# Softmax denominators in a differential-attention stage: one query per partition, reciprocals spread by DMA, later closing of groups

**Profile.** The page is one execution under the profiler, slowest core; times in us unless marked ns, Lnnn a source line. Parts: engine busy times, 40 slices in busy tenths (PEclk is TensorE's granted clock), DMA queues, the critical chain, the costliest instruction groups (busy, mean ns, idle before and its releaser), DMA issues.

```text
span 2053.4 us, 40984 instructions; the slowest of 8 cores (2036.1 to 2053.4 us)
## 1 busy us (share of the span) xinstructions
PE 1763.6 (86%) x10572; PEld 980.8 (48%) x10572; DVE 1464.8 (71%) x2650; ACT 1407.1 (69%) x2478; POOL 345.1 (17%) x501
## 2 busy tenths in 40 slices
PE   3787887788888888788888888888887999999998
PEld 2566666555656757533332222222233555565554
DVE  3788877878787785423458787878755888687676
ACT  4877769687878687445679999999933544364343
POOL 2431222323333143200020000000001200010000
PEclk9799878999999989799989999999998999999999
DMA  8321010101010003253262000000079941251221
GB/s 193 52 73 63 11 53 12 53 9 55 1 53 2 22 1 60 41 108 89 62 102 46 1 1 2 1 1 1 8 204 231 190 133 62 80 122 62 93 86 60
DMA packets 67486, 128.41 MB, mean 63 GB/s; under 512 B 26306, under 2 KB 38594, under 8 KB 65220
## 3 DMA queue, kind: packets, MB, share of 16 engines
q1 hardware_dynamic: 42324, 86.43, 14.2%
q0 software_dynamic: 24944, 39.37, 11.4%
HBM read 110.57 MB, written 34.60 MB: 71 GB/s over the span
## 4 chain that ended last, share of the span: by engine, by line
PE 51%; DVE 14%; ACT 14%; issue 12%; DMA 6%; POOL 1%; SPq 1%; DVEq 1%; ACTq 0%; POOLq 0%
PE upps L1207 11%; PE downps L1219 7%; PE pO L1137 6%; PE slot L1116 4%; ACT PT L1480 4%; DVE acc L1603 4%; PE projps L848 3%; PE dfps L1055 3%; PE coreps L947 3%; PE coreps L953 3%; DMA xr<-xl 2%; DVE PaP L1781 2%; DMA turn_in<-kTd 1%; PE dfv L1076 1%; PE coreps L950 1%
## 5 line engine op out<-in xcount | busy, mean ns | idle before, releaser
L1480 ACT ACTIVATE PT<-slot 128x1024 bf16<-128x1024 f32 x368 | 343.4, 1049 | 8.8 <-PE slot L1116 4.5
L1532 ACT ACTIVATE uacc<-upps,pp_s 128x384 f32<-128x384 f32 (+1 forms) x264 | 164.3, 634 | 235.7 <-PE upps L1207 225.8
L1841 DVE SCALAR_TENSOR_TENSOR uacc<-upps,pp_s,uacc 128x384 f32<-128x384 f32 (+1 forms) x528 | 270.5, 569 | 20.7 <-ACT uacc L1532 20.4
L1137 PE MATMUL pO<-PT,Vd 128*128 128x512 bf16 (+3 forms) x832 | 244.0, 375 | 21.1 <-DVE raw L1793 19.6
L1603 DVE SCALAR_TENSOR_TENSOR acc<-stg,pp_s,acc 128x512 f32<-128x512 f32 (+1 forms) x252 | 221.3, 886 | 8.3
L848 PE MATMUL projps<-xnT,wbuf 128*128 128x512 bf16 (+2 forms) x832 | 209.4, 401 | 7.8 <-ACT rsb L1321 3.2
L1781 DVE TENSOR_TENSOR PaP<-PaP,PT 128x1024 bf16<-128x1024 bf16 x240 | 175.5, 731 | 21.6 <-ACT PT L1480 2.4
L1116 PE MATMUL slot<-qTd,kTd 64*128 64x512 bf16 (+3 forms) x832 | 159.7, 376 | 25.6 <-ACT PT L1480 23.6
L1219 PE MATMUL downps<-Wd,act 128*128 128x512 bf16 x704 | 155.8, 382 | 3.7 <-DVE act L1851 3.4
L1207 PE MATMUL upps<-hnT,wup 128*128 128x386 bf16 (+1 forms) x1056 | 155.7, 309 | 2.1 <-DVE uacc L1841 2.1
L1116 PEld LDWEIGHTS slot<-qTd,kTd 64*128 64x128 bf16 x832 | 47.3, 93 | 198.7 <-issue 197.2
(11 more groups left out here) (235 smaller groups left out, 3317.9 us busy)
## 6 DMA issues: line engine op xcount, KB each, us to landing
out<-ht SPq DMA_DIRECT2D x48, 512.0 KB, 5.2
ht<-out SPq DMA_DIRECT2D x32, 512.0 KB, 4.1
xt<-xl SPq DMA_DIRECT2D x21, 512.0 KB, 4.2
xs<-xnT SPq DMA_DIRECT2D x8, 1024.0 KB, 4.8
xr<-xl SPq DMA_DIRECT2D x16, 512.0 KB, 5.8
wbuf<-w_in POOLq DMA_DIRECT2D x56, 128.0 KB, 4.1
Wd<-w_down POOLq DMA_DIRECT2D x22, 256.0 KB, 13.5
wup<-w_up POOLq DMA_DIRECT2D x16, 352.0 KB, 36.1
```

The source lines that it names most:

```text
L1137: ins = P.matmul(pO[:, m * 512 + off:(m + 1) * 512], lhsT=Vd[:, kb * 512 + hp * 128:kb * 512 + (hp + 1) * 128], rhs=PT[p % NPT][:, m * 512 ...
L1480: A.activation(out=PT[p % NPT][:], in_=slot(("S", p))[:], func=AF.Exp, scale=0.125).then_inc(at_act.sem, 1)
L1532: A.activation(out=uacc[n % 3][w][:, 0:N], in_=up_ps[(2 * n + w) % 6][:, 2:N + 2], func=AF.Identity, scale=pp[:, wc + 2:wc + 3], bias=pp[: ...
L1841: V.scalar_tensor_tensor(out=uacc[n % 3][w][:, 0:N], in0=up_ps[(2 * n + w) % 6][:, j:j + N], scalar=pp[:, wc + j:wc + j + 1], in1=uacc[n % ...
```

**Starting point.**

| item | value |
|---|---|
| measured time, median of 3 | 2047.6 us (2040.86 to 2048.05) |
| profiled execution: its own time | 2054.95 us |
| profiled execution: span of the slowest core | 2053.4 us (cores 2036.1 to 2053.4) |
| busy in the span: PE, DVE, ACT, POOL | 86%, 71%, 69%, 17% |
| start of scores, start of last group's den | 1050.6 us, 1486.3 us |
| two value matmuls of a pair, start to start of the next pair's (1103.69, 1104.55) | 0.86 us |
| ln and exp of rec in the small 128x16 form | 183 ns, 216 ns |
| combination of the two maps on DVE (L1800, 128x512) | 0.75 us |
| raw copied from pO (L1793), 128x1024 | 1.22 us |

**Reference program.**

```python
s = jnp.einsum('bhqd,bhkd->bhqk', q_blk, kt).astype(f32) * scale
s = jnp.where(key_pos[None, :] <= q_pos[:, None], s, -jnp.inf)
p = jax.nn.softmax(s, axis=-1).reshape(B_, H, 2, DF_BLOCK, S_)
a = p[:, :, 0] - lam * p[:, :, 1]
return jnp.einsum('bhqk,bhkv->bhqv', a.astype(vt.dtype), vt)
...
o_b = rms_norm(o_b, df_subln_w[l]) * (1.0 - lam_init)
```

**Modification.** For 15 of the 16 groups (all but the last; the small halo group 0 also stays as it was), the denominators are summed with the running sum as the stationary matrix and a single column of ones moving: 16 matmuls of one column give a 128x8 result, one query per partition and eight blocks of 128 queries. ACT takes ln and exp of that 128x8 tile. PE transposes it to 8x128 ("rows", in a slot of its own, 7 pairs behind), DVE copies it to SBUF ("rt"), and the SyncE queue writes the 4 KB to DRAM, waits, and reads them back to all 128 partitions as the 128x1024 `rec`. "o" moves from 6 pairs behind the group's last one to 14, "ms" from 11 to 17, "mix" from 13 to 20.

```diff
@@ -143,6 +143,8 @@
 
     rope_d = nc.dram_tensor("rope", [512, 512], F32, kind="Internal").ap()
 
+    rec_d = nc.dram_tensor("rec_rows", [8, 128], F32, kind="Internal").ap()
     P, A, V, G, SP = nc.tensor, nc.scalar, nc.vector, nc.gpsimd, nc.sync
     es = contextlib.ExitStack()
 
@@ -299,6 +301,8 @@
     PaccO = bufs(ph, "PaO", 2, [128, 1024], BF16)
     rec = sb(ph, "rec", [128, 1024], F32)
     rms = sb(ph, "rms", [128, 512], F32)
+    rec8 = sb(ph, "rec8", [128, 8], F32)
+    recT = sb(ph, "recT", [128, 128], F32)
     osqd = sb(ph, "osqd", [128, 512], BF16)
     pO = wide_banks(ph, "pO", 1)[0]
     SLOT = wide_banks(ph, "slot", 3)
@@ -584,6 +588,7 @@
     halo_zero = sem("halo_zero")
     xs_out = sem("xs_out")
     xs_in = [sem("xs_in%d" % i) for i in range(2)]
+    rec_out, rec_in = sem("rec_out"), sem("rec_in")
     rp_dve = tally("rp_dve", ["pc", "rm", "a", "ni", "nf", "sb"])
     rp_act = sem("rp_act")
     ev = []
@@ -630,14 +635,23 @@
     g_last = {g: n for n, (g, kb) in enumerate(pairs)}
     g_last[0] = -1
     first_of_7 = min(p for p, (g, kb) in enumerate(pairs) if kb >= 28 or groups[g][1] >= 1536)
+    spread = range(1, NG - 1)
     den_step = {g_last[g] + 3: g for g in range(NG)}
-    ms_step = {g_last[g] + 11: g for g in range(NG)}
+    rows_step = {g_last[g] + 7: g for g in spread}
+    ms_step = {g_last[g] + (17 if g in spread else 11): g for g in range(NG)}
+    raw_step = {g_last[g] + 1: g for g in range(1, NG)}
+    rt_step = {g_last[g] + 8: g for g in spread}
+    o_step = {g_last[g] + (14 if g in spread else 6): g for g in range(NG)}
+    mix_step = {g_last[g] + (20 if g in spread else 13): g for g in range(NG)}
 
     def pair_off(p):
         g, kb = pairs[p]
         return max(0, (kb - groups[g][2]) * 128)
 
-    def at_walk(halo_score, score, halo_value, value, den, ms):
+    def at_walk(halo_score, score, halo_value, value, den, rec_rows, ms):
 
         halo_score()
         score(0)
@@ -652,33 +666,37 @@
                 value(t - 1)
             if t in den_step:
                 den(den_step[t])
+            if t in rows_step:
+                rec_rows(rows_step[t])
             if t in ms_step:
                 ms(ms_step[t])
 
     ev = []
     at_walk(lambda: ev.append(("hS",)), lambda p: ev.append(("S", p)), lambda: ev.append(("hO",)), lambda p: ev.append(("O", p)),
-            lambda g: ev.append(("den", g)), lambda g: ev.append(("ms", g)))
+            lambda g: ev.append(("den", g)), lambda g: ev.append(("rows", g)), lambda g: ev.append(("ms", g)))
     at_pe = tally("at_pe", ev)
     uses = [e for e in ev if e[0] not in ("O", "hO")]
     use_n = {e: n for n, e in enumerate(uses)}
-    at_act = tally("at_act", [a for e in uses for a in {"hS": [("hP",)], "S": [("P",) + e[1:]], "den": [("dl",) + e[1:], ("dr",) + e[1:]], "ms": [("ml",) + e[1:], ("mr",) + e[1:]]}[e[0]]])
-
-    def dve_at_walk(halo_mask, acc, raw, o, mix):
+    at_act = tally("at_act", [a for e in uses for a in {"hS": [("hP",)], "S": [("P",) + e[1:]], "den": [("dl",) + e[1:], ("dr",) + e[1:]], "rows": [], "ms": [("ml",) + e[1:], ("mr",) + e[1:]]}[e[0]]])
+    def dve_at_walk(halo_mask, acc, raw, rt, o, mix):
         halo_mask()
         raw(0)
         for t in range(NP + 13):
             if t < NP:
                 acc(t)
-            if t + 2 in den_step and t > 0:
-                raw(den_step[t + 2])
-            if t - 3 in den_step:
-                o(den_step[t - 3])
-            if t - 2 in ms_step:
-                mix(ms_step[t - 2])
+            if t in raw_step:
+                raw(raw_step[t])
+            if t in rt_step:
+                rt(rt_step[t])
+            if t in o_step:
+                o(o_step[t])
+            if t in mix_step:
+                mix(mix_step[t])
 
     ev = []
     dve_at_walk(lambda: ev.append(("hm",)), lambda p: ev.extend(([("m", p)] if pairs[p][1] >= groups[pairs[p][0]][2] else []) + [("acc", p)]),
-                lambda g: ev.append(("raw", g)), lambda g: ev.extend([("o", g), ("oc", g)]), lambda g: ev.append(("mix", g)))
+                lambda g: ev.append(("raw", g)), lambda g: ev.append(("rt", g)), lambda g: ev.extend([("o", g), ("oc", g)]), lambda g: ev.append(("mix", g)))
     at_dve = tally("at_dve", ev)
     at_pool = tally("at_pool", [("sq", g) for g in range(NG)])
 
@@ -688,7 +706,12 @@
     def slot_free(e):
 
         n = use_n[e] - 3
-        return at_act.at[({"hS": "hP", "S": "P", "den": "dl", "ms": "ml"}[uses[n][0]],) + uses[n][1:]] if n >= 0 else 0
+        if n < 0:
+            return at_act.sem, 0
+        old = uses[n]
+        if old[0] == "rows":
+            return at_dve.sem, at_dve.at["rt", old[1]]
+        return at_act.sem, at_act.at[({"hS": "hP", "S": "P", "den": "dl", "ms": "ml"}[old[0]],) + old[1:]]
 
     def both(t):
 
@@ -1103,7 +1126,7 @@
         off = pair_off(p)
         ps = slot(("S", p))
         if use_n["S", p] >= 3:
-            P.wait_ge(at_act.sem, slot_free(("S", p)))
+            P.wait_ge(*slot_free(("S", p)))
         elif p == 0:
             P.wait_ge(df_dve.sem, df_dve.at["u1", NGR - 1])
         else:
@@ -1139,11 +1162,16 @@
 
     def pe_den(g):
         ps = slot(("den", g))
-        P.wait_ge(at_act.sem, slot_free(("den", g)))
+        P.wait_ge(*slot_free(("den", g)))
         if g == 0:
             P.wait_ge(at_dve.sem, at_dve.at[("hm",)])
             for kb in range(16):
                 ins = P.matmul(ps[:, 0:16], lhsT=pval[:, :], rhs=hPT[:, kb * 16:(kb + 1) * 16], start=(kb == 0), stop=(kb == 15))
+        elif g in spread:
+            P.wait_ge(at_dve.sem, at_dve.at["acc", g_last[g]])
+            for n in range(8):
+                P.matmul(ps[:, n:n + 1], lhsT=PaccP[g % 2][:, n * 128:(n + 1) * 128], rhs=pval[:, 0:1], start=(n == 0), stop=False)
+                ins = P.matmul(ps[:, n:n + 1], lhsT=PaccO[g % 2][:, n * 128:(n + 1) * 128], rhs=onesb[:, 0:1], start=False, stop=(n == 7))
         else:
             P.wait_ge(at_dve.sem, at_dve.at["acc", g_last[g]])
             for m in range(2):
@@ -1152,9 +1180,15 @@
                 ins = P.matmul(ps[:, hf], lhsT=onesb, rhs=PaccO[g % 2][:, hf], start=False, stop=True)
         ins.then_inc(at_pe.sem, 1)
 
+    def pe_rec_rows(g):
+        P.wait_ge(*slot_free(("rows", g)))
+        P.wait_ge(at_act.sem, at_act.at["dr", g])
+        P.transpose(out=slot(("rows", g))[0:8, 0:128], in_=rec8[:, 0:8], identity=identf).then_inc(at_pe.sem, 1)
     def pe_ms(g):
         n = 8 if g == 0 else 512
-        P.wait_ge(at_act.sem, slot_free(("ms", g)))
+        P.wait_ge(*slot_free(("ms", g)))
         P.wait_ge(at_pool.sem, at_pool.at["sq", g])
         P.matmul(slot(("ms", g))[:, 0:n], lhsT=ones128, rhs=osqd[:, 0:n], start=True, stop=True).then_inc(at_pe.sem, 1)
 
@@ -1223,7 +1257,7 @@
         P.wait_ge(ident_in, 16)
         pe_dn()
         df_walk(pe_df_proj, pe_df_norm, pe_df_values, pe_df_turn)
-        at_walk(pe_halo_score, pe_score, pe_halo_value, pe_value, pe_den, pe_ms)
+        at_walk(pe_halo_score, pe_score, pe_halo_value, pe_value, pe_den, pe_rec_rows, pe_ms)
         P.wait_ge(wo_in, 16 * 8)
         for ob in range(NOB):
             pe_wo(ob)
@@ -1483,6 +1517,13 @@
 
     def act_den(g):
         A.wait_ge(at_pe.sem, at_pe.at["den", g])
+        if g in spread:
+            if g > 1:
+                A.wait_ge(at_pe.sem, at_pe.at["rows", g - 1])
+            A.activation(out=rec8[:], in_=slot(("den", g))[:, 0:8], func=AF.Ln, bias=1e-30, scale=1.0).then_inc(at_act.sem, 1)
+            A.wait_ge(at_act.sem, at_act.at["dl", g])
+            A.activation(out=rec8[:], in_=rec8[:], func=AF.Exp, scale=-1.0).then_inc(at_act.sem, 1)
+            return
         if g > 0:
             A.wait_ge(at_dve.sem, at_dve.at["o", g - 1])
         else:
@@ -1547,7 +1588,7 @@
         act_dn()
         A.wait_ge(xs_out, 16 * 8)
         df_walk(act_df_proj, act_df_norm, act_df_values, lambda g: None)
-        at_walk(act_halo, act_exp, lambda: None, lambda p: None, act_den, act_ms)
+        at_walk(act_halo, act_exp, lambda: None, lambda p: None, act_den, lambda g: None, act_ms)
         for ob in range(NOB + 1):
             if ob < NOB:
                 act_hn(ob)
@@ -1792,8 +1833,17 @@
             V.wait_ge(at_dve.sem, at_dve.at["mix", g - 1])
         V.tensor_copy(out=of_group(raw, g), in_=of_group(pO, g)).then_inc(at_dve.sem, 1)
 
+    def dve_rt(g):
+        V.wait_ge(at_pe.sem, at_pe.at["rows", g])
+        if g > 1:
+            V.wait_ge(rec_out, 16 * (g - 1))
+        V.tensor_copy(out=recT[0:8, :], in_=slot(("rows", g))[0:8, 0:128]).then_inc(at_dve.sem, 1)
     def dve_o(g):
-        V.wait_ge(at_act.sem, at_act.at["dr", g])
+        if g in spread:
+            V.wait_ge(rec_in, 16 * g)
+        else:
+            V.wait_ge(at_act.sem, at_act.at["dr", g])
         V.wait_ge(at_dve.sem, at_dve.at["raw", g])
         V.tensor_tensor(out=of_group(raw, g), in0=of_group(raw, g), in1=of_group(rec, g), op=ALU.mult).then_inc(at_dve.sem, 1)
```

(10 more changed lines are left out.)

**Forecast.** The prediction took ACT, the attention stage's fullest engine, as the bound: 25 us relief, less 6 for the new chain and 4 for PE and DVE coming close, gives 15 us gained, 2033 us, range 2020 to 2052.

**After the run.** Change in run time: -0.34%.

The kernel after takes 2040.7 us (median; the kernel before, run beside it, 2048.05 us). The ratio of after to before is 0.9966, 95% interval [0.9955, 0.9977]: 7 us faster, between 5 and 9. (All ratios compare executions in the faster of the two states in which this program runs.) The profiled execution took 2043.98 us, its slowest core spans 2042.4 us, against 2054.95 and 2053.4 us before; these two single executions thus lie 11.0 us apart, more than the 7 us of all.

The account below looks back on a forecast made before the run.

Parts of the forecast that it names:

- ACT is the limit and 1.7 us a group comes off it, 25 us in all: Attention stage: ACT is fullest, 413 us busy of 437; smaller ln and exp save 1.7 us a group, 25 us.
- den on PE: Closing of each group: the denominator sums on PE stay near their size, and PE gains a small transpose per group.
- PE and DVE become nearly as full as ACT and take another 4 us: Attention stage: with ACT relieved, PE and DVE come within a few tenths of a microsecond per group, costing 4 us.
- The round trip of the reciprocals through memory lasts 7.4 us, DVE stands 1.5 us a group: Group closing: write about 2.6 us, read about 4.8, 7.4 together; DVE stands 1.5 us a group, 1.4 before.
- PE stands at ms, ACT loses 0.4 us a group, 6 us: Group closing: ms only three steps behind instead of five, so PE stands there and ACT loses about 0.4 us: 6 us.
- the term for what the new chain gives back: Group closing: the loss from the new chain, through PE standing at ms and ACT losing about 0.4 us, 6 us.

**Why the forecast had the direction right and the gain twice too large.**

The forecast was 2033 us, 15 us faster; it came out 7 us faster (ratio 0.9966 [0.9955, 0.9977]). The cause of the gain is ACT's relief: with the small ln and exp alone, in 14 groups, at the old places and without the way through memory (each group then multiplies by the reciprocals that the first one left, so the division by its own denominators is left out), the kernel ran at a ratio of 0.9855 [0.984, 0.9871], 30 us faster. The cause of its being only 7 is the new closing chain, which gives some 19 of those us back: the 15 lengths of groups (from DVE's copy of the accumulator pO to raw in one group to that in the next) add up to 410.0 us before, 400.4 with the whole change and 381.1 with the relief alone.

- **ACT is the limit and 1.7 us a group comes off it, 25 us in all: right, a little low.** ln and exp went from 2.08 to 0.38 us a group, and ACT's busy time in the stage from 415.0 to 393.2 us. The relief alone was worth 2.1 us a group (28.9 us in the lengths of 14 groups). Three more things shrank that the forecast had not counted: ACT's wait for the denominators ahead of ln, 8.0 us in all before and 0.9 after; DVE's wait for the reciprocal, 21.4 us before and 3.5 with the relief alone; and den on PE, which the forecast left near its size, went from 0.96 to 0.48 us a group. Which of them makes up the difference of 0.4 us no run takes apart.
- **PE and DVE become nearly as full as ACT and take another 4 us: wrong.** With the relief alone the stage went from 444.7 to 413.5 us on the slowest cores, with PE busy 373 of 413.5 us. No new limit took from the relief.
- **The round trip of the reciprocals through memory lasts 7.4 us, DVE stands 1.5 us a group: too long, except once.** The read took 3.7 us and the write mostly 1.43 us, 5.1 together (three writes took 2.3 to 2.8 us, for no reason that shows), and DVE stood 8.5 us in all over the groups after the first. In the first group the write took 5.35 us, while the loads of the feed-forward weights kept the DMA engines full, and DVE stood 4.7 us; the group closed meanwhile lasted 30.1 us instead of 24.9. Closing the first group as before brought 4.2 us, and the first write of that kernel, with idle engines, took 1.35 to 1.46 us, so it was not the first use that cost. The Trainium skill, "DMA: Bandwidth & Descriptors", section "Latency and other measured facts", says that the fixed part of a transfer is mostly the receipt from memory and grows with the load on it; the 1.43 and 5.35 us of this trace agree in direction, but no run here separates the memory's receipt from the queueing in the engines.
- **PE stands at ms, ACT loses 0.4 us a group, 6 us: the wait was right, its price was not what followed from it.** PE stood 19.3 us at ms (the matmul for the RMS factor) for the squares. With ms and mix (DVE's last closing step) two pairs later 2.5 us were left, and the kernel was no faster (0.9979 [0.9963, 0.9996]): PE stood 10.4 us for ACT to free a slot, and more groups had the lower clock. DVE without its wait for the read, all else of the chain in place, made the lengths 7.4 us shorter. Both fit a closing path without slack from the copied rows to the mix; that is an argument, not a measurement.
- **What the forecast left out: where the later places fall.** It counted the steps between the closing operations, but not the pairs among which they now stand. 14 to 20 pairs behind is the end of the next group where that has 20 pairs. There DVE has the masks, and the mix (0.74 us) comes directly ahead of the raw copy, DVE's copy of pO for which PE waits. The relief alone with product, ms and mix moved back to 14, 17 and 20 pairs behind went from a ratio of 0.9855 to 0.9904 [0.9873, 0.9935], and its lengths rose by 9.9 us: about 3 in the three groups of 20 pairs, 5.6 in the three of 24 that follow them, 1 in those of 28. PE's wait for the raw copy, with which a group of 24 begins, rose from 1.2 or 1.3 to 1.7 us, on every core. With the clock full throughout, groups of 20 pairs were 1.0 us longer, of 24 0.5 us, of 28 and 32 not at all.
- **And the clock.** The forecast priced PE's standing by what ACT loses meanwhile, and not by PE's clock behind it. In one of these waits PE stood 1.68 us, and for the next 3.4 us two value matmuls took 1.03 us instead of 0.60: the granted clock was at the 1.2 GHz level instead of 2.4. 4.9 of the 15 lengths per core had such a stretch after the change, 2.0 before, 1.8 with the relief alone. A group of 20 pairs with one was 1.0 us longer than without (20.3 and 19.3 us in one core of the kernel with the relief alone). About 5 of the 9.9 us of the late places go with such stretches.

So the step that failed is the term for what the new chain gives back: 6 us forecast, from PE standing at ms, about 19 measured. Of the 19 the late places make about 10, the waiting for the read about 7 and the first group's slow write about 4, less 2 by which the run with turn, copy and traffic was shorter than the run without them. The other two terms missed less and the other way: the relief was put at 25 us and measured about 29, and of the 4 us for PE and DVE as the next limits nothing showed. That the forecast came within a factor of about two is in part luck, since these misses offset part of the chain's. (The relief alone has 14 groups relieved, the change 15; at 2.1 us a group, an estimate from the 28.9 us, the chain's price is some 2 us above 19.)

These parts come from one profiled execution of each kernel on 8 cores, whose sums differ by 2 to 8 us from core to core, so the 2 us are not clear of the spread; the runs with the late places and without the wait were made on another chip than the relief alone, but their lengths of 28 and 32 pairs at full clock agree with the relief alone within 0.1 us. The ratios point the same way, but their intervals (up to 0.5% to each side) don't hold the split sharp. That the late places cost through the mix ahead of the raw copy is read from the timeline and from PE's wait for that copy; no run moved the mix alone. The weight loads were not moved either.

**What to carry to other kernels.**

Price a relief of the fullest engine and the chain that buys it separately, and measure the relief alone once: here the relief was worth 30 us and the chain took 19 of them. When work is moved "n steps behind", look at what stands at that step in the shortest stretch, not in the mean one; and look for other transfers in flight at the first use of a way through memory.

Time that a later place takes off one engine's wait is not yet time gained: shifting ms removed 17 us of PE's waiting for the squares and no time of the kernel.

**What the runs showed of the hardware.**

- A 4 KB write to memory, waited for, took 1.43 us with the DMA engines idle (share 0.01) and 5.35 us with them full (share 1.11) on one core, 1.3 to 1.5 and 5.1 to 5.9 over eight. Three of the fourteen later writes of each core took 1.8 to 3.3 us, on this core with the engines nearly idle (0.02 to 0.03), and no run shows why. The read of 4 KB to all 128 partitions, 512 KB, took 3.7 us.
- 16 matmuls of one column, each with its own 128x128 weights, took 0.48 us from the start of the first (1106.15) to the start of the scores behind them (1106.63), against 0.96 us for the four of 512 columns before (1102.41 to 1103.37); the sum "one query per partition" is cheaper on PE too, not only on ACT.
- PE's clock fell to the 1.2 GHz level behind quite short waits of PE, though not each time: some 3.4 us of it behind 1.68 us at ms, some 6.8 us behind 1.66 us for a raw copy, and none behind 1.66 us for the same raw copy on another core.
